# Input projection of a fused two-block kernel: the values' tile goes from second to last

### Which function is being tuned?

```python
h = rmsnorm(x, norm1_g[l]) * (1.0 + sc1) + sh1
proj = h @ w_in[l]                       # 1024 x 1024 @ 1024 x 1280: ten tiles of 128 columns
q, k, v, u_pool = ...                    # 4, 1, 1 and 4 tiles of 128 columns
q = apply_axial_rope(rmsnorm(q, q_norm_g[l]), tables)
k = apply_axial_rope(rmsnorm(k, k_norm_g[l]), tables)
att = blocked_gqa(q, k, v)               # 8 query heads, 2 key heads, 1024 tokens
pool = pool_mixer(u_pool, w_pool[l], pool_scale[l])   # window means, then a 128x128 product a group
mix = jnp.concatenate([att, pool], axis=-1) @ w_out[l]
```

### What does the change do?

The values' tile v becomes the last of the 14, so the pool tile p0 is made together with k, and every other tile comes one place earlier. `rotate(4)`, the last queries' rotation, is no longer done after the mixing product m3 but inside the values' tile, after its first two chunks, which are now 6 and 4. ScalarE evacuates the values directly into VN, after it has stacked the queries and the second keys and applied Silu to C1B; VectorE's copy of VN goes. GpSimd splits the weights of the sixteenth tile after it has stacked the first queries. The two halves of the stacked keys change places. The places in the tile order at which VectorE works on ADA stay 0, 1, 3 and 6.

```diff
-IN_ORDER = ("k", "v", "p0", "q0", "p1", "m0", "q1", "p2", "m1", "q2", "p3", "m2", "q3", "m3")
+IN_ORDER = ("k", "p0", "q0", "p1", "m0", "q1", "p2", "m1", "q2", "p3", "m2", "q3", "m3", "v")
...
# DMA queue
-            sp.wait_ge(acc_done, N_OUT1)
+            sp.wait_ge(qstat_done, 4)
             sp.wait_ge(hl_ready, KD)
             sp.dma_start(C1B[:, :], A["conds"][0]).then_inc(cond_in, 16)
...
# GpSimd
-            for n in range(N_OUT1 + 2):
+            for n in range(N_OUT1 + 1):
                 split_w(n, n % 2, 1 if n in MIXES else KD, first=n < 2)
...
             for step in range(3):
                 stack_queries(0, 0, step)
+            split_w(N_OUT1 + 1, 1, KD)
             normalise(0, 0)
...
# TensorE
-            for n in range(2, N_OUT1):
+            for n in range(2, N_OUT1 - 1):
...
-                elif n - 1 in TURNS:
+                elif n - 1 in TURNS and n < MIX_AT[3]:
                     rotate(TURNS[n - 1])
 
+            pe.wait_ge(w_split, N_OUT1)
+            pe.wait_ge(acc_read, N_OUT1 - 2)
+            order = (6, 4, 0, 1, 2, 3, 5, 7)
+            for k in order:
+                for w, x in ((WH, HH), (WH, HL), (WL, HH)):
+                    for c in range(2):
+                        mm = pe.matmul(acc[:, 1, HALF * c:HALF * c + HALF], w[1][:, k, :], x[:, k, HALF * c:HALF * c + HALF],
+                                       start=(k == order[0] and w is WH and x is HH), stop=(k == order[-1] and w is WL))
+                if k == order[1]:
+                    rotate(4)
+            mm.then_inc(acc_done, 1)
+
+            pe.wait_ge(acc_read, N_OUT1)
             pe.wait_ge(post_done, TURN_AT[-1] + 1)
             for t in range(TT):
                 mm = pe.transpose(turn[:, P * t:P * t + P], VN[:, P * t:P * t + P], ident)
             mm.then_inc(vt_done, 1)
             pe.wait_ge(kst_act, 2)
             pe.wait_ge(kst_dve, 2)
-            pe.wait_ge(acc_read, N_OUT1)
...
# ScalarE
-            for n in range(N_OUT1):
+            for n in range(N_OUT1 - 1):
...
-            act.wait_ge(cond_in, 64)
-            act.activation(C1B[:, :], C1B[:, :], ACT.Silu).then_inc(cond_ready, 1)
...
             act.wait_ge(post_done, TURN_AT[-1] + 1)
             stack_queries(0, 0)
             stack_keys(1)
+            act.wait_ge(cond_in, 64)
+            act.activation(C1B[:, :], C1B[:, :], ACT.Silu).then_inc(cond_ready, 1)
+            evac_wait(N_OUT1 - 1)
+            act.activation(VN[:, :], acc[:, 1, :], ACT.Copy).then_inc(acc_read, 1)
             act.wait_ge(vt_done, 1)
...
# VectorE
-            for n in range(N_OUT1):
+            for n in range(N_OUT1 - 1):
...
-                if n == 1:
-                    dve.wait_ge(acc_read, 2)
-                    dve.tensor_copy(VN[:, :], EV[1][:, :]).then_inc(post_done, 1)
-                elif n in POOLS:
+                if n in POOLS:
                     windows(n, POOLS[n])
...
             stack_keys(1)
+            dve.wait_ge(acc_read, N_OUT1)
+            dve.tensor_copy(MX[:, 4:5], eps).then_inc(post_done, 1)
             dve.wait_ge(vh_ready, 1)
```

More of the change, by code:

```diff
@@ L835, in scores @@
                         mm = pe.matmul(acc[:, u % 2, HALF * c:HALF * c + HALF], QST[s][:, h, :],
-                                       ks[:, 1 - h // 4, HALF * c:HALF * c + HALF], start=(ks is KSH), stop=(ks is KSL))
+                                       ks[:, h // 4, HALF * c:HALF * c + HALF], start=(ks is KSH), stop=(ks is KSL))
                 mm.then_inc(scores_done, 1)
@@ L1207, in stack_keys @@
                 for b in range(2):
-                    act.activation(KSH[64 * b:64 * b + 64, 1 - kv, :], KN[64 * kv:64 * kv + 64, :], ACT.Copy).then_inc(kst_act, 1)
-            for n in range(N_OUT1):
+                    act.activation(KSH[64 * b:64 * b + 64, kv, :], KN[64 * kv:64 * kv + 64, :], ACT.Copy).then_inc(kst_act, 1)
+            for n in range(N_OUT1 - 1):
                 if n == TURN_AT[-1]:
@@ L1215, in _ @@
                 src, slot = acc[:, n % 2, :], n % 2
-                if n == N_OUT1 - 1:
+                if n == MIX_AT[3]:
                     act.activation(MH[:, KD - 1, :], src, ACT.Copy, scale=vec("pool_scale", 3)).then_inc(mixh_ready, 1)
-                elif n == 1 or n in POOLS:
+                elif n in POOLS:
                     act.activation(EV[slot][:, :], src, ACT.Copy).then_inc(acc_read, 1)
@@ L1730, in stack_keys @@
                     rows = slice(64 * b, 64 * b + 64)
-                    dve.tensor_tensor(KSL[rows, 1 - kv, :], KN[64 * kv:64 * kv + 64, :], KSH[rows, 1 - kv, :].bitcast(F32),
+                    dve.tensor_tensor(KSL[rows, kv, :], KN[64 * kv:64 * kv + 64, :], KSH[rows, kv, :].bitcast(F32),
                                       ALU.subtract).then_inc(kst_dve, 1)
```

### What did one profiled run look like?

How to read it: one execution, slowest core, us unless ns; L and a number is a source line. 1 busy time by engine, 2 the same in 40 slices (tenths; PEclk the granted TensorE clock), 3 DMA queues, 4 the chain that set the end, 5 groups by cost and what they waited for, 6 DMA issues and landing times.

```text
span 2451.5 us, 30815 instructions
## 1 busy us (share of the span) xinstructions
PE 2330.2 (95%) x11310; PEld 1927.3 (79%) x11310; DVE 1118.7 (46%) x1405; ACT 775.4 (32%) x1095; POOL 865.5 (35%) x851
## 2 busy tenths in 40 slices
PE   4997887999999999999999999999999999999998
PEld 3686776777888888888787888888888888888886
DVE  7878888479641344124454334354311122222324
ACT  3127777033320222014425445362122111212210
POOL 1435554325423333223333232332223334333331
PEclk9998999999999999999999999999999999999998
DMA  7311000624211111111132111101011112111132
GB/s 307 109 51 35 17 20 15 249 103 150 73 52 47 48 51 43 52 60 50 34 109 77 37 55 36 55 30 65 30 43 47 43 51 59 45 47 45 45 129 77
DMA packets 48318, 164.84 MB, mean 67 GB/s; under 512 B 4480, under 2 KB 6272, under 8 KB 48128
## 3 DMA queue, kind: packets, MB, share of 16 engines
q1 hardware_dynamic: 48256, 164.02, 20.3%
HBM read 155.61 MB, written 8.39 MB: 67 GB/s over the span
## 4 chain that ended last, share of the span: by engine, by line
PE 80%; DVE 8%; issue 4%; ACT 3%; POOL 2%; DMA 1%; SPq 0%; DVEq 0%; ACTq 0%; POOLq 0%
PE acc L748 62%; PE turn L973 6%; PE bank L1037 3%; DVE ADA L1659 2%; DMA WF<-in_w 1%; PE bank L1015 1%; PE bank L850 1%; PE acc L961 1%; PE turn L642 1%; DVE acc L1816 1%; PE acc L684 1%; DVE HL L1639 1%; PE acc L726 1%; ACT EX L1262 1%; PE bank L1111 1%
## 5 line engine op out<-in xcount | busy, mean ns | idle before, releaser
L748 PE MATMUL acc<-HH,WH 128*128 128x512 f32 x1600 | 497.4, 392 | 7.1 <-POOL WL L542 6.7
L748 PE MATMUL acc<-HL,WH 128*128 128x512 f32 x1600 | 495.0, 391 | 0.0
L748 PE MATMUL acc<-HH,WL 128*128 128x512 f32 x1600 | 494.6, 390 | 0.0
L539 POOL TENSOR_TENSOR WH<-WF,CON 128x16 fp32r<-128x16 f32 x186 | 54.4, 293 | 1195.3 <-PE acc L748 1014.0
L542 POOL TENSOR_TENSOR WL<-WF,WH 128x1024 fp32r<-128x1024 f32 (+2 forms) x186 | 439.7, 2364 | 15.5
L748 PEld LDWEIGHTS acc<-HH,WH 128*128 128x128 f32 x1600 | 301.1, 189 | 72.3 <-issue 4.9
L748 PEld LDWEIGHTS acc<-HH,WL 128*128 128x128 f32 x1600 | 301.9, 189 | 63.1
L748 PEld LDWEIGHTS acc<-HL,WH 128*128 128x128 f32 x1600 | 301.8, 189 | 63.0
L540 POOL TENSOR_SCALAR WH<-WF 128x1008 fp32r<-128x1008 f32 (+2 forms) x186 | 194.5, 1046 | 0.0
L1946 DVE SCALAR_TENSOR_TENSOR CV<-EV,VEC,CV 128x1023 f32<-128x1023 f32 x44 | 99.1, 2253 | 204.3 <-ACT CV L1338 203.6
L1874 DVE SCALAR_TENSOR_TENSOR XT<-acc,MOD,XT 128x1024 f32 (+1 forms) x34 | 43.5, 1283 | 233.6 <-PE acc L748 233.6
(11 more groups left out here) (375 smaller groups left out, 4094.0 us busy)
## 6 DMA issues: line engine op xcount, KB each, us to landing
WF<-in_w SPq DMA_DIRECT2D x150, 512.0 KB, 3.7
ADA<-in_ada SPq DMA_DIRECT2D x15, 1024.0 KB, 12.6
BIAS<-in_bias SPq DMA_DIRECT2D x16, 576.0 KB, 3.7
XT<-in_xT SPq DMA_DIRECT2D x16, 512.0 KB, 10.1
ADA<-in_ada SPq DMA_DIRECT2D x4, 2048.0 KB, 12.0
ADA<-in_ada SPq DMA_DIRECT2D x3, 2560.0 KB, 9.2
WF<-in_w SPq DMA_DIRECT2D x24, 256.0 KB, 2.6
ADA<-in_ada SPq DMA_DIRECT2D x8, 512.0 KB, 3.6
```

The costliest lines, as they stand in the source:

```text
L539: pool.tensor_tensor(h[:, 0:FEW], f[:, 0:FEW], zero.to_broadcast([P, FEW]), ALU.add).then_inc(w_hi, 1)
L748: last = pe.matmul(acc[:, slot, HALF * c:HALF * c + HALF], w[slot][:, k, :], x[:, k, HALF * c:HALF * c + HALF], start=(k == 0 and w is WH ...
```

### How long did it take before?

| what | before |
|---|---|
| median of 3 runs | 2453.86 us (2451.72 to 2454.26) |
| the profiled execution, its own time | 2453.24 us |
| its span in the profile | 2451.5 us |
| TensorE busy | 2330.2 us (95%) |
| VectorE busy | 1118.7 us (46%) |
| ScalarE busy | 775.4 us (32%) |
| GpSimd busy | 865.5 us (35%) |

### What happened to the run time?

About level: a run takes 0.15% more time than it did.

The changed kernel takes 2456.15 us (median of 20 runs, 2452.97 to 2463.09); the kernel before, timed beside it, 2453.81 us (median of 20). The ratio is 1.0015, 95% interval 1.0009 to 1.0021: 0.15% slower, where 0.04% faster was forecast. The times of the changed kernel also spread more: 9 of its 20 lie above 2457 us, one of 20 of the kernel before. The means are therefore further apart than the medians, 2457.5 and 2453.8 us.

The account below looks back on a forecast made before the run. TensorE was taken to bound the input stage until q3 ends, then a VectorE and ScalarE chain. q3 8.6 us earlier and 6.7 us more behind it gave -1.9 us, against 0.8 for the clock: 2452.8 us, range 2449.0 to 2457.0.

Parts of the forecast that it names:

- the clock: TensorE's clock drop after idle spells: two new waits of over 3 us may each cost up to 1.8 us; 0.8 counted in all.
- The path: From q3's end through the values' tile, rotation, stacking, Silu, transposes and splitting to the scores: 26.2 us against 19.5 before.
- the values' first two chunks: First two chunks of the values' tile, behind q3 on the way to the scores: 2.7 us.
- the wait for the values' weights: Behind q3: weights split only once q3 has left their slot, 4.8 us with hand-overs, of which m3 hides 1.4.
- the transposes: Step behind VN on the way from q3 to the scores: 2.0 us.
- q3 8.6 us earlier: Input stage: with one full tile (11.0 us) removed ahead, q3 ends 8.6 us earlier, at about 174.8 us.
- the wait before m0: Input stage: TensorE reaches m0 at about 105.4 us and waits 3.3 us for p0's window means, ready at 108.7.
- both new waits: TensorE's waits at m0 and for the values' weights, each over 3 us, which may lower the clock; 0.8 us counted in all.
- the shift is carried to the end: After the start of attention nothing changes, so the shift there, -1.9 us before the clock, should reach the kernel's end.
- The strongest way to slower: Both new waits drop the clock (+3.5 us) and VectorE collisions cost another 2 us: 2457.5 us.
- collisions with VectorE: The splits and key passes collide with VectorE, for another 2 us in the slower case.

### Why was the prediction wrong?

**The outcome.** The change was forecast to win 1.9 us at the start of attention, less 0.8 for the clock, and the kernel got 2.3 us slower (2456.15 against 2453.81 us, ratio 1.0015, interval 1.0009 to 1.0021). The measured time lies inside the forecast's wide range (2449.0 to 2457.0 us), but the direction was missed. The main cause is that the full tile (11.0 us) taken away ahead of the last query tile q3 brings q3's end forward by only 4.6 us, too little to pay for the longer way from q3 to the scores (6.9 us more): TensorE now waits 5.5 us at m0, the first mixing product, for the window means of the first pool tile p0, and then runs some microseconds at low clock. Two traces of old and new order in which TensorE reaches the third tile at the same time (75.3 and 75.2 us) show it. From there q3's end comes after 105.3 us in the old order and 100.7 in the new. From q3's end to the first pass over the scores it is 19.5 us in the old order and 26.4 in the new. The net is 2.2 us later (200.1 and 202.3), close to the 2.3 us between the medians; the means are 3.7 us apart, and what makes up the rest of that is not shown.

**The path was right; that its second half came out to 0.2 us was luck.** The prediction said that q3's end and then the chain over rotation, stacking, Silu, evacuation, transposes and splitting set the start of attention, 26.2 us long; 26.4 were measured. Errors inside cancel: it took the values' first two chunks at full clock (2.7 us), but behind the wait for the values' weights they took 4.6, and it took the transposes at low clock (2.0 us), but they took 1.09, with TensorE idle for only 1.7 us ahead of them. The other steps came out some 0.8 us shorter in all.

**The step that failed: q3 8.6 us earlier.** It was 4.6 us, and two terms account for the 4.0 missing. The first is the wait before m0, put at 3.3 us and measured 5.5 in all five traces that keep the changed kernel's ADA places. VectorE's last window op was counted with the 1.2 us that it took before, but in the new order it starts 0.04 us behind GpSimd's split of a full tile's weights (102.09 us, 2.34 long) and takes 3.38. A small window op ahead of it took 0.87 us instead of 0.17, and counted from TensorE's third tile, VectorE reached the means about as much sooner (0.7 us). The second term is the low clock behind the wait, about 1.8 us here; 0.8 was allowed for both new waits together, and both had one. The Trainium skill, SBUF — State Buffer, section "SBUF: two separate sides", says that VectorE and GpSimd share a pair of ports which one of them holds for a whole instruction while the other is fully blocked, also where the VectorE op has two SBUF inputs and the GpSimd op reads SBUF. The trace agrees: the split ends at 102.09 + 2.34 = 104.43 us and the window op 1.08 us later, about its own length.

**Shown by runs.** With VectorE's second group of modulation (ADA) work moved behind the window means, so that m0 finds them ready, the window op took 1.23 us and m0 did not wait; q3 ended at 171.8 us instead of 175.9, the first pass came at 198.1 instead of 202.3, and the kernel took 2452.09 us, 4.1 less than the changed kernel (ratio to the kernel before 0.9996, 0.9987 to 1.0005). With the splitting of the values' weights left out, so that the values' tile uses the last query tile's split weights, the wait ahead of it fell from 3.0 to 1.4 us, the low clock behind it went, and the way from q3 to the scores was 23.2 us instead of 26.4; the kernel took 2454.72 us (ratio 1.0003, 0.9994 to 1.0012), an interval that overlaps the changed kernel's. The first wait is thus the main one; that the second adds to the whole time is shown in the trace and only likely in the times.

**The baseline was one execution.** The start of attention in the kernel before was read as 202.8 us. Its trace had a low-clock stretch in the third tile (12.76 us instead of 11.2) and another just ahead; a second trace of the same order without them gives 200.1. The changed kernel's two traces differ likewise, 202.3 and 203.7. Read one against one, the pair said that attention starts 0.5 us sooner, which is the luck of the trace of before. Like against like, from the third tile's start to the first pass over the scores (or to the pass added ahead of it), it is 124.8 us in the old order and 127.1 and 127.1 in the new where that tile ran at full clock, and 126.3 against 128.1 and 128.1 where it took 12.8 us: the new order is 1.8 to 2.3 us longer either way.

**That the shift is carried to the end** holds at most on average. An extra VectorE pass of 1.2 us ahead of the scores raised the mean by 1.1 us in the kernel before and by 1.8 in the changed one (there the median rose by 3.7), but single runs of one kernel lie up to 10 us apart. Two executions of the changed kernel ended 5.5 us apart in the order opposite to their attention starts. At about 625 us one of them waited 2.7 us for weights whose load was issued 2.6 us later, behind a VectorE pass drawn out to 3.4 us, and then ran at low clock; no other trace has that wait. Why the changed kernel has long runs more often (9 of 20 runs above 2457 us, one of 20 before) stays open. A late start of attention may have a part in it: with the 1.2 us pass added, the kernel before had 4 of 11 above 2457 us and the changed kernel 6 of 7, and with the first wait removed none of 11 was.

The strongest way to slower that was named had both new waits dropping the clock and collisions with VectorE for another 2 us, and was priced at 2457.5 us, 3.6 over the kernel before. Both waits did drop the clock. The collision that counted was another than the one named: not behind q3, but a weight split with a window op, ahead of m0.

### What carries over to other kernels?

When a tile is taken from ahead of a chain, look up when the other engine has the input of the next dependent product. Where that engine is nearly full (VectorE was busy 32.7 of 40 us there), a TensorE that arrives 11 us sooner may well wait, and here the 5.5 us of wait were paid again with about 1.8 us of low clock. Re-time each VectorE op with two SBUF inputs against the GpSimd splits at its new place. For an effect of 2 us, take the baseline from two traces or more, as one low-clock stretch costs nearly as much (1.6 us here).

### What did the runs show of the hardware?

Waits of TensorE of 2.9 us or more ahead of m0 and of the values' tile were followed by some microseconds at 1.2 GHz each time: in the changed kernel behind the 5.5 and the 3.0 us wait, and it went away with either wait. A wait of 1.2 to 1.4 us had none behind it. Between the two it went either way: behind waits of 1.9 to 2.2 us the third tile took 12.8 us in three of the eight traces and 11.2 in the other five, in the old order as in the new. The Trainium skill, TensorE: Matmul & The Clock Gate, section "What's actually happening", says that the number and the length of the slow matmuls at a kernel's start differ from run to run of one kernel; the trace agrees in so far as the third tile, in mid-stage, differs in the same way.

A 128x1024 VectorE op of 1.2 us took 3.38 us beside a GpSimd split that began 0.04 us earlier, in all five traces that have the two side by side. It ended 1.08 us behind the split. The same holds at about 607 us in two traces of the changed kernel: one VectorE pass began at 607.78, 0.92 us behind the start of a GpSimd op that ran from 606.86 to 610.10, and took 3.40 us; in the other trace it began at 606.53, 1.04 us behind the start of a shorter GpSimd op that ran from 605.49 to 607.49, and took 2.04 us. Both passes ended 1.08 us behind the GpSimd op that was running when they began. So what such a pass costs is read from where that op ends, and a shift of a microsecond or so between the two engines changed it by 1.4 us there.
